# mLSTM heads of a hybrid decoder layer: norm products amid the gate projections, gate gains on ScalarE and gate times numerator ahead of the root, Sqrt table loaded ahead of the last squares

## Chip, cores and metric

One Trainium2 chip, the program on all 8 of its cores. The time is the device time of the slowest core in microseconds, the median of several runs. Each core computes 256 tokens of the prompt and a decoding sequence of 4 tokens, 260 columns in all, with no exchange between cores.

## What is computed

One decoder layer: an input projection, two token mixers side by side (4 mLSTM heads with a recurrent state, and sliding-window attention), an output projection, a layer norm, a gated feed-forward network, a second layer norm. All of it is in fp32. What matters here is the end of the mLSTM mixer:

```python
h = num / jnp.maximum(jnp.abs(den), jnp.exp(-m_row))[..., None]
...
h = h * lax.rsqrt(jnp.mean(h * h, -1, keepdims=True) + NORM_EPS)
h_ml = (h.reshape(B, L, ML_WIDTH) * ml_g * jax.nn.sigmoid(mo.astype(f32))).astype(x.dtype)
...
x = layer_norm(ALPHA * x + mix @ w_out, ln1_g, ln1_b)
```

The kernel folds divisor and norm into one factor. With d = max(den², exp(-2m)) and s = mean(num²) over the 128 rows of a head, a head's output is num · g · (1 + tanh(mo/2)) / sqrt(4·(s + eps·d)).

## The kernel before

Activations stand turned: features on the 128 partitions, tokens (260) along the free axis. Weights come in slabs of 128 output features, numbered as steps: 18 to 21 (`MO + h`) are the projections of the output gates, 22 to 29 (`WO`) the output projection, from 30 (`F1`) the feed-forward network. A product keeps fp32 precision with three passes: the slab is rounded on ScalarE (`whi`, L990 by way of `round_behind`), the rest is formed on GpSimd (L514, four pieces a slab up to step 24), and TensorE multiplies high by high, low by high, high by low (L663 to L665), 8 tiles of 3 matmuls a step. Up to three slabs are rounded ahead; a slab's place is free when the step three (rounded) or four (raw) before it is done, and ScalarE's and SyncE's queues wait for that in order. Steps use two PSUM accumulators in turn (`bank_free`): a step waits until the one two before it was taken out. Steps 22 and 23 are done as a pair, tile by tile, in the order of `MIX_ORDER` (4, 5, 6, 7, then 0 to 3): the window's four tiles first, then one tile for each head.

Every engine's order is written out by hand, with semaphores between. For head h:

- `head_sums(h)` (TensorE, L743) forms numerator (bank 2 or 3) and denominator (bank 6 or 7), ten matmuls in six kinds. From head 2 on it waits for `head_mixed`, since the banks are used in turn.
- `squares_of(h)` (ScalarE, L1073 and L1074) squares both; `heads_sq` counts the heads.
- `head_norm(h)` (TensorE, L765) averages the squared numerator over the partitions.
- `divisor(h)` (VectorE, L1389 and L1391) forms s + eps·d.
- `root_of(h)` (ScalarE, L1079) takes the root, which needs the Sqrt table.
- `scale_head(h)` (VectorE) takes the reciprocal (L1397) and multiplies the numerator (L1398).
- `mix_head(h)` (VectorE) forms (gate + 1)·g (L1406) and the product with it (L1407); it counts `head_mixed`.
- `round_mix(k)` (ScalarE, L990) and `split_mix(i)` (VectorE, L1412) give the two parts that the pair multiplies.

`open_gate(h)` (ScalarE, L1064) takes a gate out of its accumulator with a Tanh, but gate 2 with a copy; its Tanh comes later (L1236), beside that of gate 3. `load_table` is an activation of one column that brings a table in. TensorE calls, in order: sums 0, step 19, window values, norm 0, sums 1, step 20, norm 1, sums 2, step 21, norm 2, sums 3, then the pair with norm 3 ahead of its third tile (i = 2) and 9 matmuls of ones (`keep_warm(9)`, L803, 18 passes) ahead of its last.

Of the kernel before, what the change touches and what calls it, by code (L numbers as in the profile page):

```python
# [17 lines left out]
ALU = mybir.AluOpType  # L18
ACT = mybir.ActivationFunctionType
# [5 lines left out]
KD = D // P  # L25
# [3 lines left out]
T = OWN + DT  # L29
# [8 lines left out]
H = 4  # L38
# [21 lines left out]
MK, SK, SV, SQ, MV, MQ, MO, WO, F1 = 0, 4, 5, 6, 10, 14, 18, 22, 30  # L60
# [27 lines left out]
def last_slab(step):  # L88
# [9 lines left out]
SLOT_ORDER = [("new_kv", 0), ("decode_scores", 0), ("decode_probs", 0), ("decode_values", 0), ("v_tokens", 0), ("v_tokens", 1),  # L98
              ("scores", 0), ("v_tokens", 2), ("scores", 1), ("scores", 2), ("scores", 3)]

MIX_ORDER = (4, 5, 6, 7, 0, 1, 2, 3)
# [7 lines left out]
def slot(name, i=0):  # L109

    return SLOT_ORDER.index((name, i)) + 1
# [28 lines left out]
def bass_hymba_step(nc, io):  # L140
# [3 lines left out]
    def sem(name):  # L144
        return nc.alloc_semaphore(name)

    with ExitStack() as ctx:
        psum = ctx.enter_context(nc.psum_tensor("psum", [P, 8, 512], F32))
        bank = [psum[:, i] for i in range(8)]
# [12 lines left out]
        gml = a.sb("gml", [P, H])  # L162
# [53 lines left out]
        d = Store(nc, wkv_at, ring_at)  # L216
        kvh, kvl, kv_raw = [], [], []
        for n, width in (("k", KVW), ("v", VGW)):
# [7 lines left out]
        bias = dk.sb("bias", [P, 2, 8, SPAN])  # L226
# [9 lines left out]
        dsq = dv.sb("dsq", [P, 2, T])  # L236
# [11 lines left out]
        gate = e.sb("gate", [P, H, T])  # L248
# [3 lines left out]
        mix = e.sb("mix", [P, KD, T])  # L252
# [55 lines left out]
        slot_full, slot_taken = sem("slot_full"), sem("slot_taken")  # L308
        proj_taken, mo_taken = sem("proj_taken"), sem("mo_taken")
# [4 lines left out]
            "kw_done state_full state_taken own_turned own_ready rows_ready erows_ready u_turned u_taken".split())  # L314
        k_turned, k_tokens, rows_one, den_ready = (sem(n) for n in "k_turned k_tokens rows_one den_ready".split())
        exponents_ready, a_exp, fades_kept, qs_ready = sem("exponents_ready"), sem("a_exp"), sem("fades_kept"), sem("qs_ready")
        heads_full, heads_sq, ssq_full, sq_sum, head_root, late_gates, head_mixed = (
            sem(n) for n in "heads_full heads_sq ssq_full sq_sum head_root late_gates head_mixed".split())
        kw_own, upd_full, upd_done = sem("kw_own"), sem("upd_full"), sem("upd_done")
        (win_full, win_max, win_snk, win_exp, win_normed, win_turned, win_copied, win_out, win_mixed, sv_turned, sv_tokens) = (  # L320
            sem(n) for n in "win_full win_max win_snk win_exp win_normed win_turned win_copied win_out win_mixed sv_turned sv_tokens".split())
# [43 lines left out]
        def acc(step):  # L365
            if step in range(F1, F2):
                return psum[:, (step - F1) // 2 % 2 * 5 + (step - F1) % 2, 0:TG]
            return bank[step % 2][:, 0:TX if step in (SK, SV) else T]
# [19 lines left out]
        with nc.Block() as block:  # L388
# [204 lines left out]
            def _(pe):  # L593
# [97 lines left out]
                def projection(step, middle=None):  # L691
                    lo = 0 if step in (SK, SV) else W
                    product(step, xoh[:, :, lo:TX], xol[:, :, lo:TX], middle=middle)
# [66 lines left out]
                def head_norm(h):  # L760

                    pe.wait_ge(heads_sq, h + 1)
                    if h >= 2:
                        pe.wait_ge(head_mixed, h - 1)
                    pe.matmul(bank[4 + h % 2][:, 0:T], head_mean[:], nsq[:, h % 2], start=True, stop=True).then_inc(ssq_full, 1)  # L765
# [175 lines left out]
                pe.wait_ge(states_in, 16)  # L941
                pe.wait_ge(win_copied, 2 * len(stages))
                head_sums(0)
                projection(MO + 1)
                window_values(3)
                pe.wait_ge(slot_taken, len(SLOT_ORDER))
                head_norm(0)
                head_sums(1)
                projection(MO + 2)
                pe.wait_ge(win_mixed, len(stages))  # L950
                head_norm(1)
                head_sums(2)
                projection(MO + 3)
                head_norm(2)
                head_sums(3)

                def beside_heads(i):
# [6 lines left out]
                for step in range(WO + 2, F1):  # L964
# [4 lines left out]
                    if step - WO - 3 in range(3):  # L969

                        i = step - WO - 3
# [16 lines left out]
            def _(act):  # L988
                own = Ordered(act, act_own)
# [21 lines left out]
                def round_behind(step):  # L1011

                    round_slab(PLACE[step] + HI_SLOTS)
# [37 lines left out]
                def window_mix(i):  # L1051
                    c, pair = stages[i]
                    act.wait_ge(win_out, i + 1)
                    copy(mix[:, 4 + 2 * pair:6 + 2 * pair, c * P:c * P + P], bank[5][:, 0:SPAN].rearrange("p (r q) -> p r q", r=2)).then_inc(win_mixed, 1)

                def load_table(function):

                    nc.scalar.activation(table_call[:], one[:], function)

                def open_gate(h):  # L1060

                    slab_full(act, MO + h)
                    if h != 2:
                        nc.scalar.activation(gate[:, h], acc(MO + h), ACT.Tanh, scale=0.5).then_inc(mo_taken, 1)  # L1064
                    else:
                        copy(gate[:, h], acc(MO + h)).then_inc(mo_taken, 1)

                def squares_of(h):
                    act.wait_ge(heads_full, h + 1)
                    if h >= 2:  # L1070
                        act.wait_ge(ssq_full, h - 1)
                        act.wait_ge(head_mixed, h - 1)
                    nc.scalar.activation(nsq[:, h % 2], bank[2 + h % 2][:, 0:T], ACT.Square)  # L1073
                    nc.scalar.activation(dsq[:, h % 2], bank[6 + h % 2][:, 0:T], ACT.Square).then_inc(heads_sq, 1)  # L1074

                def root_of(h):

                    act.wait_ge(sq_sum, h + 1)
                    nc.scalar.activation(dsq[:, h % 2], dsq[:, h % 2], ACT.Sqrt, scale=4.0).then_inc(head_root, 1)  # L1079

                def round_mix(k):
                    copy(mixh[:, k], mix[:, k]).then_inc(mix_hi, 1)
# [133 lines left out]
                round_behind(MO + 1)  # L1216
                open_gate(1)
                window_mix(3)
                root_of(0)
                squares_of(1)  # L1220
                round_behind(MO + 2)
                open_gate(2)
                act.wait_ge(win_mixed, len(stages))
                act.wait_ge(slot_taken, slot("decode_values"))
                for k in MIX_ORDER[0:H]:
                    round_mix(k)
                root_of(1)
                squares_of(2)
                for k in MIX_ORDER[H:H + 2]:
                    act.wait_ge(head_mixed, k + 1)  # L1230
                    round_mix(k)
                root_of(2)
                round_behind(MO + 3)
                open_gate(3)
                act.wait_ge(mo_taken, H - 1)
                nc.scalar.activation(gate[:, 2], gate[:, 2], ACT.Tanh, scale=0.5).then_inc(late_gates, 1)  # L1236
                squares_of(3)
                load_table(ACT.Sqrt)
                root_of(3)
                for k in MIX_ORDER[H + 2:KD]:  # L1240
                    act.wait_ge(head_mixed, k + 1)
                    round_mix(k)
                act.wait_ge(gb_in, 64)
                copy(xgh[:, :, T:TG], gb[:, 0:2].rearrange("p i k -> p k i")).then_inc(gained_hi, 1)
                for step in range(WO, F1):
# [39 lines left out]
            def _(dve):  # L1285
# [97 lines left out]
                def divisor(h):  # L1383

                    d = dsq[:, h % 2]
                    dve.wait_ge(heads_sq, h + 1)
                    if h == 0:
                        dve.wait_ge(spread[2], 16)
                    own(nc.vector.tensor_tensor(d, d, em2[:, h], ALU.max))  # L1389
                    dve.wait_ge(ssq_full, h + 1)  # L1390
                    nc.vector.scalar_tensor_tensor(d, d, NORM_EPS, bank[4 + h % 2][:, 0:T], ALU.mult, ALU.add).then_inc(sq_sum, 1)  # L1391

                def scale_head(h):

                    d = dsq[:, h % 2]
                    dve.wait_ge(head_root, h + 1)
                    own(nc.vector.reciprocal(d, d))  # L1397
                    own(nc.vector.tensor_tensor(mix[:, h], bank[2 + h % 2][:, 0:T], d, ALU.mult))  # L1398

                def mix_head(h):  # L1400

                    if h < 2:
                        dve.wait_ge(mo_taken, h + 1)
                    else:
                        dve.wait_ge(late_gates, 1)
                    own(nc.vector.tensor_scalar(gate[:, h], gate[:, h], 1.0, gml[:, h:h + 1], ALU.add, ALU.mult))  # L1406
                    nc.vector.tensor_tensor(mix[:, h], mix[:, h], gate[:, h], ALU.mult).then_inc(head_mixed, 1)  # L1407

                def split_mix(i):
                    k = MIX_ORDER[i]  # L1410
                    dve.wait_ge(mix_hi, i + 1)
                    nc.vector.tensor_tensor(mixl[:, k], mix[:, k], mixh[:, k].bitcast(F32), ALU.subtract).then_inc(mix_split, 1)  # L1412
# [279 lines left out]
                sum_weights(3)  # L1692
                for h in range(2):
                    divisor(h)
                    scale_head(h)
                    mix_head(h)
                divisor(2)
                for i in range(H):
                    split_mix(i)
                scale_head(2)  # L1700
                split_mix(H)
                split_mix(H + 1)
                mix_head(2)
                divisor(3)
                split_mix(H + 2)
                scale_head(3)
# [168 lines left out]
```

## Time and profile before

| | |
|---|---|
| median of 3 runs | 542.29 us (541.35 to 544.93) |
| the profiled execution | 542.34 us |
| its span on the slowest core, core 0 | 540.6 us |
| spans of the eight cores | 534.0 to 540.6 us |
| TensorE busy | 515.1 us, 95% |
| VectorE, ScalarE, GpSimd busy | 299.8, 203.5, 177.5 us |
| the stretch of the heads, on core 0 | about 269 to 301 us |

The page gives busy times of the engines, the span in 40 slices and the chain of work that ended last. PE is TensorE, PEld its weight loads, DVE VectorE, ACT ScalarE, POOL GpSimd, SPq the queue of SyncE. L663 is line 663 of the kernel. PEclk is the granted clock of TensorE, 1.00 for 2.4 GHz and 0.50 for 1.2 GHz. In timelines, overlapping instructions of one line are merged with their count (x18).

### The profile page before, as it was taken

What the parts mean: (1) busy time and instruction counts of PE and PEld (TensorE: products, weight loads), DVE (VectorE), ACT (ScalarE), POOL (GpSimd) and SP (SyncE); (2) the same over time, 40 slices, a digit from 0 to 9 for tenths busy, and PEclk for the clock granted to TensorE, in tenths of its full rate; (3) what the DMA queues carried; (4) which work ended last, traced back from release to release, by engine and by line L of the source; (5) the groups of instructions that cost most, each with busy time, mean ns of one, the idle gap of its engine ahead of it and who ended that gap; (6) DMA issues with size and microseconds to landing.
All of it is one profiled execution on the core that took longest, in us unless ns stands there. A gap on an engine that the chain in (4) does not pass through costs nothing.

```text
span 540.6 us, 9317 instructions; the slowest of 8 cores (534.0 to 540.6 us)
## 1 busy us (share of the span) xinstructions
PE 515.1 (95%) x3798; PEld 484.2 (90%) x3798; DVE 299.8 (55%) x579; ACT 203.5 (38%) x336; POOL 177.5 (33%) x203
## 2 busy tenths in 40 slices
PE   9899999899999999999999998999999999999990
PEld 8798898888998899978888888999999999999980
DVE  3622210241212572476758697689897997556644
ACT  3602120221102322065456455345565645544422
POOL 0200000000000744045653483264655654443323
PEclk9999999999999999999999998999999999999996
DMA  7870235602310042335231553467756556566613
GB/s 217 279 193 9 79 40 79 146 11 80 118 40 1 0 143 95 88 125 162 79 113 55 163 158 104 118 176 199 202 180 192 172 182 186 157 175 181 184 55 79
DMA packets 26338, 67.79 MB, mean 125 GB/s; under 512 B 4156, under 2 KB 9240, under 8 KB 26168
## 3 DMA queue, kind: packets, MB, share of 16 engines
q1 hardware_dynamic: 26296, 67.20, 43.6%
q8 instruction: 30, 0.49, 0.4%
q14 instruction: 12, 0.10, 0.1%
HBM read 63.88 MB, written 3.44 MB: 125 GB/s over the span
## 4 chain that ended last, share of the span: by engine, by line
PE 81%; DVE 9%; DMA 3%; ACT 3%; issue 1%; SPq 1%; POOL 0%; ACTq 0%; DVEq 0%
PE psum L663 15%; PE psum L664 15%; PE psum L665 15%; PE psum L644 5%; PE psum L646 5%; PE psum L645 5%; PE psum L628 4%; PE psum L630 4%; PE psum L629 4%; PE psum L700 2%; DMA wkraw<-in_wK 2%; DVE dsq L1397 1%; DVE pw L1362 1%; DMA raw<-in_wO 1%; PE psum L796 1%
## 5 line engine op out<-in xcount | busy, mean ns | idle before, releaser
L514 POOL TENSOR_TENSOR wlo<-raw,whi 128x256 fp32r<-128x256 f32 x149 | 144.2, 985 | 319.9 <-ACT whi L990 319.8
L990 ACT ACTIVATE whi<-raw 128x1024 fp32r<-128x1024 f32 (+1 forms) x90 | 93.3, 1041 | 109.7 <-DMA raw<-in_wF 45.2
L663 PE MATMUL psum<-xgh,whi 128*128 128x262 f32 x352 | 101.1, 287 | 2.0 <-DVE xgl L1487 2.0
L664 PE MATMUL psum<-xgl,whi 128*128 128x262 f32 x352 | 100.6, 286 | 0.0
L665 PE MATMUL psum<-xgh,wlo 128*128 128x262 f32 x352 | 100.4, 285 | 0.0
L1512 DVE TENSOR_TENSOR wlo<-raw,whi 128x768 fp32r<-128x768 f32 (+1 forms) x73 | 76.2, 1046 | 40.4 <-ACT whi L990 40.1
L663 PEld LDWEIGHTS psum<-xgh,whi 128*128 128x128 f32 x352 | 67.2, 191 | 2.5 <-DVE xgl L1487 2.2
L664 PEld LDWEIGHTS psum<-xgl,whi 128*128 128x128 f32 x352 | 67.3, 191 | 0.0
L665 PEld LDWEIGHTS psum<-xgh,wlo 128*128 128x128 f32 x352 | 67.1, 191 | 0.0
L646 PE MATMUL psum<-wvh,xl 128*128 128x256 f32 x224 | 63.4, 283 | 0.0
L644 PE MATMUL psum<-wvh,xh 128*128 128x256 f32 x224 | 63.3, 283 | 0.0
L645 PE MATMUL psum<-wvl,xh 128*128 128x256 f32 x224 | 63.1, 282 | 0.0
L663 PE MATMUL psum<-hh,whi 128*128 128x260 f32 x176 | 50.1, 285 | 0.5 <-POOL wlo L514 0.5
L665 PE MATMUL psum<-hh,wlo 128*128 128x260 f32 x176 | 49.9, 283 | 0.0
L664 PE MATMUL psum<-hl,whi 128*128 128x260 f32 x176 | 49.7, 283 | 0.0
L628 PE MATMUL psum<-wkh,xh 128*128 128x512 f32 x112 | 44.7, 399 | 3.0 <-DVE wkl L1531 1.5
L630 PE MATMUL psum<-wkh,xl 128*128 128x512 f32 x112 | 44.3, 396 | 0.0
L629 PE MATMUL psum<-wkl,xh 128*128 128x512 f32 x112 | 44.3, 396 | 0.0
L1291 DVE TENSOR_TENSOR xl<-xraw,xh 128x512 fp32r<-128x512 f32 x28 | 17.8, 687 | 46.3 <-ACT xh L990 46.3
L1298 DVE COPY vs<-psum 128x256 f32<-128x256 f32 x26 | 9.8, 419 | 60.7 <-PE psum L646 60.7
L644 PEld LDWEIGHTS psum<-wvh,xh 128*128 128x128 f32 x224 | 42.3, 189 | 0.9 <-issue 0.6
L645 PEld LDWEIGHTS psum<-wvl,xh 128*128 128x128 f32 x224 | 42.2, 188 | 0.2
(326 smaller groups left out, 1066.7 us busy)
## 6 DMA issues: line engine op xcount, KB each, us to landing
raw<-in_wF SPq DMA_DIRECT2D x44, 512.0 KB, 4.5
raw<-in_w SPq DMA_DIRECT2D x16, 512.0 KB, 3.6
xraw<-in_xp SPq DMA_DIRECT2D x28, 256.0 KB, 4.9
raw<-in_wA SPq DMA_DIRECT2D x14, 512.0 KB, 3.9
raw<-in_wO SPq DMA_DIRECT2D x8, 512.0 KB, 3.6
raw<-in_w SPq DMA_DIRECT2D x8, 384.0 KB, 3.2
wvraw<-in_wV SPq DMA_DIRECT2D x4, 520.0 KB, 13.5
wkraw<-in_wK SPq DMA_DIRECT2D x4, 512.0 KB, 9.0
```

The source lines that it names most:

```text
L514: ins = nc.gpsimd.tensor_tensor(wlo[:, s % RAW_SLOTS, part], raw[:, s % RAW_SLOTS, part], whi[:, s % HI_SLOTS, part].bitcast(F32), ALU.sub ...
L628: pe.matmul(out[:], x[:, k, tok], kvh[0][:, k], start=(k == 0), stop=False)
L629: pe.matmul(out[:], x[:, k, tok], kvl[0][:, k], start=False, stop=False)
L630: last = pe.matmul(out[:], r[:, k, tok], kvh[0][:, k], start=False, stop=(k == KD - 1))
L644: pe.matmul(out, x[:, k, tok], kvh[1][:, k, cols], start=(k == 0), stop=False)
L645: pe.matmul(out, x[:, k, tok], kvl[1][:, k, cols], start=False, stop=False)
L646: last = pe.matmul(out, r[:, k, tok], kvh[1][:, k, cols], start=False, stop=(k == KD - 1))
L663: pe.matmul(out, a_hi, xhi[:, k], start=first, stop=False)
L664: pe.matmul(out, a_hi, xlo[:, k], start=False, stop=False)
L665: return pe.matmul(out, a_lo, xhi[:, k], start=False, stop=final)
L990: copy = lambda dst, src, scale=1.0: nc.scalar.activation(dst, src, ACT.Copy, scale=scale)
L1512: nc.vector.tensor_tensor(wlo[:, s % RAW_SLOTS, part], raw[:, s % RAW_SLOTS, part], whi[:, s % HI_SLOTS, part].bitcast(F32), ALU.subtract) ...
```

## The change

TensorE: the norm products of heads 0, 1 and 2 are issued in the middle of steps 19, 20 and 21 (ahead of tile 4) instead of behind them; two waits move ahead of the steps concerned. ScalarE: a new `gain_gate(h)` forms g·gate + g in place with one Identity activation whose scale and bias are columns in memory, in place of VectorE's L1406. For heads 0 and 1 it stands ahead of `root_of(0)`; for heads 2 and 3 behind the late Tanh and ahead of the Sqrt table load, which itself moves ahead of `squares_of(3)`. `root_of(1)` moves ahead of the slab of step 23 (`round_behind(MO + 2)`) and of gate 2; `squares_of(2)` ahead of the roundings of the window's tiles; the slab of step 24 (`round_behind(MO + 3)`) behind `squares_of(3)`. VectorE: `open_head(h)` multiplies numerator and gate before the root is there; `scale_head` keeps the reciprocal alone and `mix_head` one product. The splits are interleaved anew. The filler and the pair's order stay.

```diff
@@ -941,17 +941,14 @@
                 pe.wait_ge(states_in, 16)
                 pe.wait_ge(win_copied, 2 * len(stages))
                 head_sums(0)
-                projection(MO + 1)
+                pe.wait_ge(slot_taken, len(SLOT_ORDER))
+                projection(MO + 1, lambda: head_norm(0))
                 window_values(3)
-                pe.wait_ge(slot_taken, len(SLOT_ORDER))
-                head_norm(0)
                 head_sums(1)
-                projection(MO + 2)
                 pe.wait_ge(win_mixed, len(stages))
-                head_norm(1)
+                projection(MO + 2, lambda: head_norm(1))
                 head_sums(2)
-                projection(MO + 3)
-                head_norm(2)
+                projection(MO + 3, lambda: head_norm(2))
                 head_sums(3)
 
                 def beside_heads(i):
@@ -1064,6 +1061,16 @@
                         nc.scalar.activation(gate[:, h], acc(MO + h), ACT.Tanh, scale=0.5).then_inc(mo_taken, 1)
                     else:
                         copy(gate[:, h], acc(MO + h)).then_inc(mo_taken, 1)
+
+                def gain_gate(h):
+
+                    if h < 2:
+                        act.wait_ge(mo_taken, h + 1)
+                    elif h == 2:
+                        act.wait_ge(late_gates, 1)
+                    else:
+                        act.wait_ge(mo_taken, H)
+                    nc.scalar.activation(gate[:, h], gate[:, h], ACT.Identity, scale=gml[:, h:h + 1], bias=gml[:, h:h + 1]).then_inc(gates_gained, 1)
 
                 def squares_of(h):
                     act.wait_ge(heads_full, h + 1)
@@ -1216,30 +1223,36 @@
                 round_behind(MO + 1)
                 open_gate(1)
                 window_mix(3)
+                for h in range(2):
+                    gain_gate(h)
                 root_of(0)
                 squares_of(1)
+                root_of(1)
                 round_behind(MO + 2)
                 open_gate(2)
                 act.wait_ge(win_mixed, len(stages))
                 act.wait_ge(slot_taken, slot("decode_values"))
+                squares_of(2)
                 for k in MIX_ORDER[0:H]:
                     round_mix(k)
-                root_of(1)
-                squares_of(2)
-                for k in MIX_ORDER[H:H + 2]:
-                    act.wait_ge(head_mixed, k + 1)
-                    round_mix(k)
+                act.wait_ge(head_mixed, 1)
+                round_mix(0)
                 root_of(2)
-                round_behind(MO + 3)
+                act.wait_ge(head_mixed, 2)
+                round_mix(1)
                 open_gate(3)
                 act.wait_ge(mo_taken, H - 1)
                 nc.scalar.activation(gate[:, 2], gate[:, 2], ACT.Tanh, scale=0.5).then_inc(late_gates, 1)
+                for h in range(2, H):
+                    gain_gate(h)
+                load_table(ACT.Sqrt)
                 squares_of(3)
-                load_table(ACT.Sqrt)
+                round_behind(MO + 3)
+                act.wait_ge(head_mixed, 3)
+                round_mix(2)
                 root_of(3)
-                for k in MIX_ORDER[H + 2:KD]:
-                    act.wait_ge(head_mixed, k + 1)
-                    round_mix(k)
+                act.wait_ge(head_mixed, 4)
+                round_mix(3)
                 act.wait_ge(gb_in, 64)
                 copy(xgh[:, :, T:TG], gb[:, 0:2].rearrange("p i k -> p k i")).then_inc(gained_hi, 1)
                 for step in range(WO, F1):
@@ -1390,21 +1403,21 @@
                     dve.wait_ge(ssq_full, h + 1)
                     nc.vector.scalar_tensor_tensor(d, d, NORM_EPS, bank[4 + h % 2][:, 0:T], ALU.mult, ALU.add).then_inc(sq_sum, 1)
 
+                def open_head(h):
+
+                    dve.wait_ge(heads_sq, h + 1)
+                    dve.wait_ge(gates_gained, h + 1)
+                    own(nc.vector.tensor_tensor(mix[:, h], bank[2 + h % 2][:, 0:T], gate[:, h], ALU.mult))
+
                 def scale_head(h):
 
                     d = dsq[:, h % 2]
                     dve.wait_ge(head_root, h + 1)
                     own(nc.vector.reciprocal(d, d))
-                    own(nc.vector.tensor_tensor(mix[:, h], bank[2 + h % 2][:, 0:T], d, ALU.mult))
 
                 def mix_head(h):
 
-                    if h < 2:
-                        dve.wait_ge(mo_taken, h + 1)
-                    else:
-                        dve.wait_ge(late_gates, 1)
-                    own(nc.vector.tensor_scalar(gate[:, h], gate[:, h], 1.0, gml[:, h:h + 1], ALU.add, ALU.mult))
-                    nc.vector.tensor_tensor(mix[:, h], mix[:, h], gate[:, h], ALU.mult).then_inc(head_mixed, 1)
+                    nc.vector.tensor_tensor(mix[:, h], mix[:, h], dsq[:, h % 2], ALU.mult).then_inc(head_mixed, 1)
 
                 def split_mix(i):
                     k = MIX_ORDER[i]
@@ -1692,15 +1705,19 @@
                 sum_weights(3)
                 for h in range(2):
                     divisor(h)
+                    open_head(h)
                     scale_head(h)
                     mix_head(h)
+                for i in range(2):
+                    split_mix(i)
                 divisor(2)
-                for i in range(H):
+                for i in range(2, H + 1):
                     split_mix(i)
                 scale_head(2)
-                split_mix(H)
+                open_head(2)
+                mix_head(2)
                 split_mix(H + 1)
-                mix_head(2)
+                open_head(3)
                 divisor(3)
                 split_mix(H + 2)
                 scale_head(3)
```

## Rows read from the trace of the kernel before

**Rows 1.** The page, busy time of each engine.

```profile
PE 515.1 (95%) x3798; PEld 484.2 (90%) x3798; DVE 299.8 (55%) x579; ACT 203.5 (38%) x336; POOL 177.5 (33%) x203
```

**Rows 2.** Windows of core 0: span, then PE, PEld, DVE, ACT, POOL busy (x), PEclk, DMA.

```profile
290.00:301.00 11.00, 9.07 (x70) 8.42 (x68) 8.78 (x16) 5.34 (x12) 2.79 (x4) 1.00 0.01 3
```

**Rows 3.** The chain of waits in order of time: start us, us, what.

```profile
296.21 1.70 DVE dsq L1397
...
299.70 0.44 DVE mixl L1412
```

**Rows 4.** Timeline of TensorE: start us, us, instruction, [idle before <-releaser].

```profile
274.81 1.08 PE L796 MATMUL psum<-ptw,svtok 128*64 128x256 f32 x8
...
278.44 0.47 PE L663 MATMUL psum<-xoh,whi 128*128 128x260 f32 x1
...
281.48 0.60 PE L765 MATMUL psum<-nsq,head_mean 128*128 128x260 f32 x2
281.92 0.59 PE L751 MATMUL psum<-dcy,vtok 128*128 128x256 f32 x2
...
287.80 0.70 PE L751 MATMUL psum<-dcy,vtok 128*128 128x256 f32 x2
...
291.70 0.39 PE L663 MATMUL psum<-mixh,whi 128*128 128x260 f32 x1 [1.02 <-ACT gate L1064]
...
292.88 0.60 PE L765 MATMUL psum<-nsq,head_mean 128*128 128x260 f32 x2
...
297.11 2.17 PE L803 MATMUL psum<-ones 128*128 128x128 f32 x18
300.19 0.39 PE L663 MATMUL psum<-mixh,whi 128*128 128x260 f32 x1 [0.91 <-DVE mixl L1412]
```

**Rows 5.** Timeline of ScalarE, the same columns.

```profile
274.98 1.06 ACT L990 ACTIVATE whi<-raw 128x1024 fp32r<-128x1024 f32 x1 [2.25 <-PE psum L665]
...
276.60 1.28 ACT L1079 ACT_TABLE_LOAD   x1
277.90 0.42 ACT L1079 ACTIVATE dsq<-dsq 128x260 f32<-128x260 f32 x1
...
288.90 1.04 ACT L990 ACTIVATE whi<-raw 128x1024 fp32r<-128x1024 f32 x1
289.96 1.28 ACT L1064 ACT_TABLE_LOAD   x1
...
291.54 0.41 ACT L1236 ACTIVATE gate<-gate 128x260 f32<-128x260 f32 x1
...
292.12 0.39 ACT L1074 ACTIVATE dsq<-psum 128x260 f32<-128x260 f32 x1
```

**Rows 6.** ScalarE: the group of L1122, 340 to 470 us; then the timeline at 530.

```profile
L1122 ACT ACTIVATE x<-x,gb 128x260 f32<-128x260 f32 x8 | 4.7, 591 | 0.0
...
530.74 3.33 ACT L1116 ACTIVATE y<-z,gb 128x260 f32<-128x260 f32 x6 [2.64 <-DVE z L1471]
```

**Rows 7.** Timeline of VectorE, the same columns.

```profile
286.93 0.35 DVE L1406 TENSOR_SCALAR gate<-gate,gml 128x260 f32<-128x260 f32 x1
287.31 0.43 DVE L1407 TENSOR_TENSOR mix<-mix,gate 128x260 f32<-128x260 f32 x1
...
296.13 1.77 DVE L1397 RECIPROCAL dsq<-dsq 128x260 f32<-128x260 f32 x1
```

**Rows 8.** Windows 322 to 332: PE busy (x), PEclk, DMA share, GB/s; core 0, core 1.

```profile
322.00:332.00 10.00, 8.00 (x49) 0.83 0.33 107
...
322.00:332.00 10.00, 8.01 (x62) 1.00 0.42 135
```

**Rows 9.** The same in single microseconds, core 0: first and last of four.

```profile
326.00:327.00 1.00, 0.95 (x4) 0.52 0.00 0
...
329.00:330.00 1.00, 1.00 (x9) 0.78 0.72 283
```

**Rows 10.** Spans and mean granted clock: the median of die 0.

```profile
die 0 (median of its cores): 540.4 us, clock 0.988
```

More of the change, by code:

```diff
@@ L316, in bass_hymba_step @@
         exponents_ready, a_exp, fades_kept, qs_ready = sem("exponents_ready"), sem("a_exp"), sem("fades_kept"), sem("qs_ready")
-        heads_full, heads_sq, ssq_full, sq_sum, head_root, late_gates, head_mixed = (
-            sem(n) for n in "heads_full heads_sq ssq_full sq_sum head_root late_gates head_mixed".split())
+        heads_full, heads_sq, ssq_full, sq_sum, head_root, late_gates, gates_gained, head_mixed = (
+            sem(n) for n in "heads_full heads_sq ssq_full sq_sum head_root late_gates gates_gained head_mixed".split())
         kw_own, upd_full, upd_done = sem("kw_own"), sem("upd_full"), sem("upd_done")
```

## Prediction

> **What bounds the kernel now.** I read the views in this order: the busy times, the cores, the chain of waits, then each engine's timeline for the stretch that the diff touches. TensorE is busy for 95% of the span [rows 1], so anything done on another engine counts only where it makes TensorE wait. From 290 to 301 us TensorE is busy 9.07 of 11.00 us [rows 2]; this is the place to look. The chain of waits runs there through VectorE: a reciprocal of 1.70 us, then product, gate, product, a rounding on ScalarE, a split, and the last tile at 300.19 [rows 3]. That chain looks like 10 us to be won. The timeline of TensorE says otherwise [rows 4]: it waits 1.02 us before 291.70 (for the last gate, which frees the accumulator of step 23) and 0.91 us before 300.19 (for the last split), and some 0.2 us ahead of head 3's sums at 287.80 (for product 1). From 297.11 it runs `keep_warm`, 2.17 us of filler that the change keeps. So the chain can come forward by 10 us and the end by only about 2.1 us, the sum of these waits, and only if no new one appears. The question is therefore what TensorE waits for in the new order.
>
> What comes behind 300.19 hangs on the end of the pair of steps 22 and 23: the slabs for steps 26 and 27 are requested when these two free their slots, and the residual, centring and splits follow. I take any gain or loss at 300.19 through to the end, one for one.
>
> **Sum, first half (heads 0 and 1).** TensorE's work up to head 1's sums is only reordered: the norm product of head 0 moves from behind step 19 into it (0.46 us: 281.48 to 281.92 for that of head 1, and a small gap), so step 19 ends at 274.81 + 0.46 = 275.27, and head 1's sums still end at 278.44 [rows 4]. ScalarE rounds its slab behind step 19, so 0.46 us later than 274.98 [rows 5]: rounding from 275.44, gate 1, and the window copy to 276.58 + 0.46 = 277.04. New are two gains, Identity with a scale and a bias from memory. The trace has that form at 128x260: 0.59 us each, and six in 3.33 us, so 0.55 from start to start [rows 6]. The cheapest row that could stand for it is the Tanh from memory at 0.41 [rows 5]. I take 0.59, since the operands are the same. Gains end at 278.08, the load of the Sqrt table (1.28) at 279.38, root 0 (0.42) at 279.82, against 278.32 before. The two squares of head 1, which waited for TensorE's sums before, now follow root 0: 279.40 + 0.31 + 0.28 + 0.38 (the steps from start to start of such instructions, and the last one whole) = 280.37. TensorE reaches the middle of step 20 at 278.44 + 1.52 = 279.96 and now wants the norm product of head 1 there: **new wait 0.45 us**. Step 20 ends at 278.44 + 3.04 + 0.46 + 0.45 = 282.4.
>
> VectorE: gate times numerator (a product, 0.43 [rows 7]) now lies under the table load and costs nothing; uncovered it costs 0.43 a head. Reciprocal 0 runs 279.87 to 281.65, the remaining product to 282.12. Head 2's sums need it (`head_mixed`) and start at 282.4: 0.3 us of room. Divisor 1 ends at 282.93, root 1 at 283.39; ScalarE waits for it about 2 us with the slab of step 23 queued behind. That slab is rounded by 284.34, GpSimd's four pieces (2.8 us in the profile) end at 287.2, and step 23 needs them at 290.6: hidden by 3 us. Reciprocal 1 ends at 285.2, product 1 at 285.67, 2.1 us earlier than 287.31 + 0.43 [rows 7].
>
> **Second half (heads 2 and 3).** Head 2's sums run 282.4 to 284.5, its squares (0.4 behind, then 0.66) to 285.56, so the norm product in the middle of step 21, about 286.0, does not wait. Step 21 ends at 288.05. Product 1 (285.67) is there long before, so the 0.2 us wait at 287.80 is gone, and head 3's sums end at 290.2. Root 2 is given at 287.5 and done at 287.95, one rounding (to 288.26) follows, then the chain on ScalarE that decides. Before, it was: load 289.96, gate 3, gate 2, squares of head 3 ended at 292.12 + 0.39 = 292.51 [rows 5]. Now the slab's rounding (1.04) and the sums are off it, so the load starts at 288.27, but two gains and a second load come in front of the squares:
> 288.27 + 1.30 (load) + 0.28 (gate 3) + 0.43 (gate 2, whole, since the gain needs it) + 0.55 + 0.61 (gains) + 1.30 (load) + 0.11 (table call) + 0.28 + 0.38 (squares) = **293.51**. That is 1.0 us later than before although it starts 1.7 us earlier. Gate 3 is open at 289.96, so step 23 does not wait: the 1.02 us are gone. But TensorE does two tile pairs (1.44 us) from 290.2 and wants head 3's norm product at 291.65: **new wait 1.9 us**. The stall has moved from the gate to the squares.
>
> From the norm product to the filler is 297.11 - 292.88 = 4.23 us, of which 0.06 is a wait [rows 4]. New: 293.56 + 4.17 = 297.73, filler to 299.90. Does the last split hold this up? Product 2 at 291.8, divisor 3 to 294.83, root 3 to 295.3, the split before it, reciprocal (1.77, [rows 7]) to 297.1, product to 297.57, rounding 298.0, split 298.5. That is before 299.90, so TensorE's own order decides: the last tile starts at 299.90 instead of 300.19, **0.3 us earlier**. Waits check it: 0.2 + 1.02 + 0.91 + 0.2 of small gaps go, 0.45 + 1.9 come.
>
> The rounding of step 24's slab moves from 288.90 to 293.4, GpSimd is through with it at 297.3; step 24 starts at about 300.9, so 3.5 us cover it. No transfer is moved; the queue of the loads waits on the same ends of steps.
>
> Bounds. If the gains cost 0.41 and nothing of the table call shows, the four gains save 0.18 each, two on either half, and the squares of head 3 end at 293.1: gain 0.7. If the small gaps between ScalarE's instructions are 0.1 longer at each of the new ones: gain 0.
>
> **Two rules weighed.** ScalarE's load takes 1.28 us and the next instruction begins 0.02 us behind it (276.60, 277.90 in [rows 5]). The Trainium skill (ScalarE: Activation LUTs, section What ACT_TABLE_LOAD costs) puts a switch at about 2.66 us with a drain of 1.38; by that the squares of head 3 would end 1.38 us later and the kernel be 1.1 us slower; the trace does not bear the drain out. The same page (section Rules for kernel authors) sends additions and products to VectorE; here the gain takes 0.36 on VectorE [rows 7] and 0.59 on ScalarE, and left on VectorE the last squares would end 1.16 us sooner, by which the saving would be 1.4 us.
>
> **The rivals.**
> *A, the sum above:* 0.3 us less, 542.0.
> *B, slower: TensorE's clock falls at the new wait.* After the wait of 2.0 us at 326 us, the granted clock fell to 0.5 (1.2 GHz) in four of the eight cores (0, 2, 4, 7) and stayed at 1.00 in the others; of the eight rows those of cores 0 and 1 are shown, both busy for 8.0 of the same 10 us [rows 8]. In core 0 it was low for about 3.4 us (0.96 + 1 + 1 + 0.44, from the four rows 326 to 330) [rows 9]. After the waits of 1.02 and 0.91 us it stayed at 1.00 [rows 2]. A wait of 1.9 us is near the one that does it. Half speed for 3.4 us, while TensorE sets the pace, costs 1.7 us: 542.3 - 0.3 + 1.7 = 543.7. It decides from a wait of somewhere between 1.0 and 2.0 us, and the slowest of eight cores counts, and core 0's 540.6 stands beside a median of 540.4 for its die [rows 10]. Against it: it did not happen at half the cores even at 2.0, and the cores that did not drop at 326 have 1.7 us in hand.
> *C, the change does what it says:* the last tile follows the last split. This wants ScalarE's chain to be 1.4 us shorter than I sum, or the squares not to wait for the gains. Last tile at 298.5: 1.7 us less, 540.6. For it: the chain of waits runs all the way over VectorE [rows 3]. Against: the filler ends at 299.9 by TensorE's own count.
> *D, the gain needs a table of its own* behind Tanh: two more loads of 1.28, one in each half, both in front of squares that TensorE waits for: 2.6 us more, 544.6. Against: Identity runs under Sqrt and under Silu in this trace (L1116, L1122) with no idle time or load ahead of the latter [rows 6].
>
> **Numbers.** A 0.50, B 0.30, C 0.12, D 0.03, and 0.05 for what I haven't seen. The base is the profiled run, 542.34 with a span of 540.6 (1.7 us lie around it), beside a median of 542.29 of the runs; the sum is a difference and applies to either. Predicted 542.0. Below it C reaches to 540.6; above it B to 543.7. I leave out D and the outer part of each: 540.7 to 543.8. About 1% (5.4 us) is what a measurement can tell from no change; no rival reaches it: faster 0.01, same 0.97, slower 0.02.
>
> **What would show it.** In the profile after: the wait for the gate before step 23 gone; a wait of 0.3 to 0.6 us in the middle of step 20 and one of 1.6 to 2.0 us before head 3's norm product, both for ScalarE's squares; no wait before the last tile; last split 1.2 to 1.5 us ahead of it; two instructions of 0.59 us ahead of each table load. The sum is wrong if the last tile is still released by a split (C), if a load stands in front of a gain (D), or if the clock reads 0.5 around 294 (B).

## The result, and the profile after

The changed kernel takes 545.14 us (median of 16 runs), the kernel before, run beside it, 542.91: a ratio of 1.0043, interval 1.0031 to 1.0055. It is slower by 2.3 us. The forecast was 542.0 in a range up to 543.8. The rival "TensorE's clock falls at the new wait" is the one that came true, and on top of it the wait is longer than summed (2.17 us, not 1.9).

The changed kernel's slowest core is core 5. Its head 0 sums start at 271.27, against 269.54 in core 0 of the kernel before, so 1.73 us are to be taken off when its rows are held beside [rows 4, 5, 7]. First the windows over the stretch (PE busy, PEclk, DMA share, GB/s), then TensorE's timeline:

```profile
290.00:301.00 11.00, 8.37 (x47) 0.84 0.13 50
```

```profile
282.10 0.71 PE L765 MATMUL psum<-nsq,head_mean 128*128 128x260 f32 x2
...
284.08 0.59 PE L751 MATMUL psum<-dcy,vtok 128*128 128x256 f32 x2
...
287.79 0.60 PE L765 MATMUL psum<-nsq,head_mean 128*128 128x260 f32 x2
...
289.67 0.59 PE L751 MATMUL psum<-dcy,vtok 128*128 128x256 f32 x2
...
296.42 1.24 PE L765 MATMUL psum<-nsq,head_mean 128*128 128x260 f32 x2 [2.17 <-ACT dsq L1081]
...
302.08 2.17 PE L803 MATMUL psum<-ones 128*128 128x128 f32 x18
```

```profile
PE psum L663 <- ACT gate L1061: 0.5, 1, 0.5
```

TensorE is busy for 8.37 of 11 us (before 9.07, [rows 2]), and the clock is 0.84 there, which before was 1.00; moved by the 1.73 us, the window reads the same 8.37 and 0.84. The wait for the gate is down from 1.02 to 0.5, the one for the last split gone; new is 2.17 us before head 3's norm product. That product then takes 1.24 instead of 0.60, and from its start to the filler are 5.66 us instead of 4.23 [rows 4]. The clock by microseconds, core 5:

```profile
296.00:297.00 1.00, 0.58 (x1) 0.67 0.00 0
297.00:298.00 1.00, 1.00 (x5) 0.50 0.06 16
...
299.00:300.00 1.00, 1.00 (x7) 0.62 0.02 8
300.00:301.00 1.00, 1.00 (x10) 1.00 0.00 0
```

ScalarE and VectorE, same core:

```profile
277.18 1.06 ACT L987 ACTIVATE whi<-raw 128x1024 fp32r<-128x1024 f32 x1 [2.70 <-PE psum L665]
...
278.67 1.09 ACT L1073 ACTIVATE gate<-gate,gml 128x260 f32<-128x260 f32 x2
279.78 1.28 ACT L1086 ACT_TABLE_LOAD   x1
...
284.67 0.42 ACT L1086 ACTIVATE dsq<-dsq 128x260 f32<-128x260 f32 x1 [2.62 <-DVE dsq L1404]
...
290.43 0.42 ACT L1086 ACTIVATE dsq<-dsq 128x260 f32<-128x260 f32 x1 [1.56 <-DVE dsq L1404]
...
291.18 1.28 ACT L1061 ACT_TABLE_LOAD   x1
...
293.20 1.10 ACT L1073 ACTIVATE gate<-gate,gml 128x260 f32<-128x260 f32 x2
294.32 1.28 ACT L1055 ACT_TABLE_LOAD   x1
295.61 0.20 ACT L1055 ACTIVATE table_call<-one 128x1 f32<-128x1 f32 x1
...
295.99 0.38 ACT L1081 ACTIVATE dsq<-psum 128x260 f32<-128x260 f32 x1
```

```profile
279.37 0.43 DVE L1410 TENSOR_TENSOR mix<-psum,gate 128x260 f32<-128x260 f32 x1 [3.19 <-ACT gate L1073]
...
287.00 0.83 DVE L1420 TENSOR_TENSOR mix<-mix,dsq 128x260 f32<-128x260 f32 x1
287.76 1.84 DVE L1425 TENSOR_TENSOR mixl<-mix,mixh 128x260 fp32r<-128x260 f32 x2
...
289.97 0.42 DVE L1404 SCALAR_TENSOR_TENSOR dsq<-dsq,psum 128x260 f32<-128x260 f32 x1
```

```profile
278.31 2.79 POOL L514 TENSOR_TENSOR wlo<-raw,whi 128x256 fp32r<-128x256 f32 x4 [2.77 <-ACT whi L987]
286.11 3.20 POOL L514 TENSOR_TENSOR wlo<-raw,whi 128x256 fp32r<-128x256 f32 x4 [5.01 <-ACT whi L987]
```

The two pairs of gains (1.09 and 1.10 us) stand ahead of each table load, and the squares of head 3 end at 296.37, behind the second load. Product 1 (287.00) takes 0.83 us and two splits 1.84, where 0.43 and 0.77 were due; GpSimd works from 286.11 on. The trace of the kernel before had this already; in its core 0 two splits beside GpSimd took 1.36 us:

```profile
292.09 1.36 DVE L1412 TENSOR_TENSOR mixl<-mix,mixh 128x260 fp32r<-128x260 f32 x2
```

```profile
290.02 2.79 POOL L514 TENSOR_TENSOR wlo<-raw,whi 128x256 fp32r<-128x256 f32 x4 [4.33 <-ACT whi L990]
```

In core 1 of the changed kernel the clock stayed up. There the tile behind the filler starts 1.93 us after the filler's first pass, not 2.17, as the rows of matmuls overlap by a little:

```profile
298.22 2.17 PE L803 MATMUL psum<-ones 128*128 128x128 f32 x18
300.15 0.36 PE L663 MATMUL psum<-mixh,whi 128*128 128x260 f32 x1
```

For all that follows I use one measure, free of where a core starts: from the start of head 0's sums (the first matmul of L751) to the start of the pair's last tile (the first matmul behind the filler). In the kernel before it is 300.19 - 269.54 = 30.65 in all eight cores. Within one kernel it differs by 0.1 us at most between cores whose clock stays up.

| kernel | sums 0 to norm 3 | to the last tile | cores whose clock fell in between | ratio to before (interval) |
|---|---|---|---|---|
| before | 23.35 | 30.65 | 0 of 8 | 1 |
| changed | 25.13 | 32.5 to 32.7; core 1: 31.21 | 7 of 8 | 1.0043 (1.0031 to 1.0055) |
| changed, again | 25.14 | 32.5 to 32.75 | 8 of 8 | 1.0054 (1.0035 to 1.0072) |
| GpSimd held | 23.98 | 30.05 | 0 | 559.12 beside 560.51 us |
| filler in the wait | 25.14 | 31.2 | 0 | 560.92 beside 560.51 us |
| the same, again | 25.15 | 31.2 | 0 | 1.0010 (0.9997 to 1.0023) |
| load behind squares | 23.62 | 30.36 | 0 | 560.47 beside 560.51 us |
| gains on VectorE | 23.01 | 29.08 | 0 | 0.9984 (0.9967 to 1.0001) |
| before, norms 0 to 2 amid | 23.83 | 31.12 | 0 | 562.56 beside 560.51 us |
| before, norms 1, 2 amid | 23.83 | 31.12 | 0 | 1.0003 (0.9989 to 1.0017) |
| before, norms 0, 2 amid | 23.36 | 30.66 | 0 | 0.9999 (0.9985 to 1.0012) |
| before, load ahead | 24.55 | 31.0; core 2: 32.17 | 1 | 1.0021 (1.0005 to 1.0037) |
| reordered | 22.23 | 28.2 | 0 | 0.9959 (0.9940 to 0.9977) |
| reordered, less filler | 22.23 | 28.03 | 0 | 0.9962 (0.9943 to 0.9980) |

Four rows give medians without a ratio: on the chip of these runs the granted clock read 0.81 from about 360 us on in every kernel, so their times decide nothing, while the stretch of the heads ends ahead of that and its rows hold.

### The profile page after: what moved, and what is told of

Read it like the earlier page. It is cut to its first block, busy times and chain, and to the rows that moved or that the text cites. A ratio compares the mean times of both kernels' runs of the same rounds, so it can differ in the third digit from the quotient of the medians.

```text
span 543.1 us, 9318 instructions; the slowest of 8 cores (536.8 to 543.1 us)
## 1 busy us (share of the span) xinstructions
PE 517.1 (95%) x3798; PEld 486.2 (90%) x3798; DVE 299.9 (55%) x575; ACT 204.7 (38%) x340; POOL 180.5 (33%) x203
## 4 chain that ended last, share of the span: by engine, by line
PE 76%; DMA 8%; DVE 8%; ACT 4%; issue 1%; SPq 1%; POOL 0%; ACTq 0%; DVEq 0%
PE psum L663 15%; PE psum L664 14%; PE psum L665 14%; PE psum L644 4%; PE psum L646 4%; PE psum L645 4%; DMA xraw<-in_xp 4%; PE psum L628 4%; PE psum L630 4%; PE psum L629 4%; PE psum L700 2%; DMA wkraw<-in_wK 2%; ACT whi L987 1%; DVE pw L1375 1%; DMA raw<-in_w 1%
## 5 line engine op out<-in xcount | busy, mean ns | idle before, releaser
L514 POOL TENSOR_TENSOR wlo<-raw,whi 128x256 fp32r<-128x256 f32 x149 | 146.3, 1000 | 320.4 <-ACT whi L987 319.9
L1525 DVE TENSOR_TENSOR wlo<-raw,whi 128x768 fp32r<-128x768 f32 (+1 forms) x73 | 78.5, 1077 | 40.8 <-ACT whi L987 40.5
```

The lines of the kernel that those rows point to most:

```text
L514: ins = nc.gpsimd.tensor_tensor(wlo[:, s % RAW_SLOTS, part], raw[:, s % RAW_SLOTS, part], whi[:, s % HI_SLOTS, part].bitcast(F32), ALU.sub ...
L1525: nc.vector.tensor_tensor(wlo[:, s % RAW_SLOTS, part], raw[:, s % RAW_SLOTS, part], whi[:, s % HI_SLOTS, part].bitcast(F32), ALU.subtract) ...
```

## The experiments

**GpSimd held.** The changed kernel, with

```diff
+                    if step == WO + 1:
+                        pool.wait_ge(sq_sum, 3)
```

> The changed kernel, with GpSimd held until VectorE has given divisor 2 before it forms the low part of step 23's slab. In the changed kernel product 1 takes 0.83 us and the first two splits 0.92 each while GpSimd works on that slab, and 0.42 and 0.36 elsewhere. Theory (VectorE is slowed by GpSimd's work beside it): they fall to about 0.43 and 0.35, root 2 comes 1.2 us sooner, TensorE's wait before head 3's norm product shrinks from 2.17 to about 1.5 us; the last tile of the pair starts 30.3 us after head 0's sums where the clock stays up (before 30.65, changed 33.0) and 31.8 where it falls; ratio to before 1.000 to 1.002. Rival (ScalarE's order alone makes root 2 late): durations may fall, but root 2 and the wait of 2.17 stay, ratio 1.004.

VectorE in core 0 (head 0's sums at 273.64), GpSimd, and the wait that is left:

```profile
289.37 0.43 DVE L1422 TENSOR_TENSOR mix<-mix,dsq 128x260 f32<-128x260 f32 x1
290.02 0.77 DVE L1427 TENSOR_TENSOR mixl<-mix,mixh 128x260 fp32r<-128x260 f32 x2 [0.22 <-ACT mixh L989]
...
291.17 0.42 DVE L1406 SCALAR_TENSOR_TENSOR dsq<-dsq,psum 128x260 f32<-128x260 f32 x1
291.51 2.17 DVE L1427 TENSOR_TENSOR mixl<-mix,mixh 128x260 fp32r<-128x260 f32 x3
```

```profile
291.74 3.22 POOL L516 TENSOR_TENSOR wlo<-raw,whi 128x256 fp32r<-128x256 f32 x4 [8.27 <-DVE dsq L1406]
```

```profile
297.62 0.71 PE L767 MATMUL psum<-nsq,head_mean 128*128 128x260 f32 x2 [1.18 <-ACT dsq L1083]
```

Product 1 is back at 0.43 and the two splits at 0.77 together. The operation that gives root 2 its input starts 291.17 - 273.64 = 17.53 us after the sums, in the changed kernel 289.97 - 271.27 = 18.70: 1.17 us sooner. The three splits beside GpSimd's new place (291.74) take 2.17 now, where the changed kernel had 1.10, so the slowing went with GpSimd. The last tile comes at 30.05 (30.3 expected; the 33.0 given there for the changed kernel should read 32.7). The theory holds: without the slowing, and with the clock up in both, the last tile comes 1.15 us sooner (31.2 to 30.05). Ahead of step 23's first tile TensorE now waits 0.3 us for GpSimd's held work, in place of 0.5 for the gate. The wait of 1.18 us brought the clock down in no core.

**Filler in the wait.** The changed kernel, with

```diff
                     if i == 2:
+                        keep_warm(8, bank[6])
                         head_norm(3)
```

> The changed kernel, with 8 matmuls of ones (16 passes, about 1.9 us) ahead of head 3's norm product, inside the wait of 2.17 us. No other work moves. Theory (the clock that falls in this wait is most of the loss): the idle time falls under 0.6 us, the granted clock stays at 1.00 in the stretch of the heads in all cores, the norm product starts when it did, and the last tile 1.5 us sooner, 31.5 us after head 0's sums; time about 1.5 us under the changed kernel, ratio to before 1.0015. Rival (the loss is the wait itself, the low clock is hidden by the wait for the last split): ratio stays 1.004.

> The same kernel as the one with filler in the wait (the changed kernel with 8 matmuls of ones ahead of head 3's norm product), for its time beside more runs; the first look gave the interval, 31.2 us with the clock up in all cores, but its times could not be told from those of before. Theory: 31.2 us again and no fall in the stretch, so 1.5 us under the changed kernel; ratio to before 1.000 to 1.003, since the interval is 0.55 us over before's. Rival (more matmuls only move the fall elsewhere): the clock falls in the stretch, or the ratio is 1.004 again.

The second of the two, core 6:

```profile
294.88 1.95 PE L803 MATMUL psum<-ones 128*128 128x128 f32 x16
297.22 0.71 PE L765 MATMUL psum<-nsq,head_mean 128*128 128x260 f32 x2 [0.39 <-ACT dsq L1082]
```

The norm product starts 25.15 us after the sums, exactly as without the filler, so nothing ahead of it moved. But it takes 0.71 instead of 1.24, the clock stays up in all eight cores of both runs, and the last tile is at 31.2 instead of 32.7. So the low clock costs 1.5 us, and 0.55 us are left as loss without it. The ratio says the same: 1.0010, where the changed kernel has 1.0043 and 1.0054.

**The changed kernel again.**

> The changed kernel itself, unaltered, on the chip of the runs beside it, so that they can be compared with it. Theory: the last tile of the pair starts 31.2 us after head 0's sums in cores whose clock stays up, and 32.7 in cores where it falls behind the wait of 2.17 us, which is most of them; ratio to before 1.003 to 1.005. Rival (the fall in seven of eight cores was a chance of one run): it falls in at most half of the cores here.

The clock fell in 8 of 8 cores, 15 of 16 with the first run. In this place, after a wait of 2.17 us, it is the rule.

**The load behind the squares**, the changed kernel with

```diff
-                load_table(ACT.Sqrt)
                 squares_of(3)
+                load_table(ACT.Sqrt)
```

> The changed kernel, with the Sqrt table load back behind the squares of head 3, where it was before. Theory (the load in front of the squares is what TensorE waits for): the wait before head 3's norm product falls from 2.17 to about 0.7 us, the clock stays at 1.00, root 3 is not later, since the load ends while TensorE and VectorE make divisor 3; last tile about 30.0 us after head 0's sums, ratio to before 0.999. Rival (the gains or the late root 2 are the cause): the wait stays above 1.5 us, ratio 1.003 or more. By the change's own reason for the move, root 3 would now wait for its table and the last split be late by up to 1.3 us.

```profile
PE psum L765 <- ACT dsq L1081: 0.7, 1, 0.7
PE psum L663 <- DVE mixl L1425: 0.2, 1, 0.2
```

Norm product 1.5 us sooner, no fall of the clock, last tile at 30.36: the load in front of the squares costs the changed kernel 0.85 us by itself and, by way of the clock, 2.3. The expectation was 0.36 us too good; 0.17 of it is a wait for the last split, the rest I did not trace. The move's own aim, a root 3 that finds its table, is worth that little.

**Gains on VectorE**, the changed kernel without `gain_gate`, and in `open_head`

```diff
-                    dve.wait_ge(gates_gained, h + 1)
+                    if h < 2:
+                        dve.wait_ge(mo_taken, h + 1)
...
+                    own(nc.vector.tensor_scalar(gate[:, h], gate[:, h], 1.0, gml[:, h:h + 1], ALU.add, ALU.mult))
```

> The changed kernel, but VectorE forms the gains (one operation of 0.36 us ahead of gate times numerator), not ScalarE; all else as changed. Theory (the two gains of 0.55 to 0.6 us each on ScalarE are half of what delays the squares): no wait amid step 20, root 0 comes 1.1 us sooner, the squares of head 3 at least 1.1 us sooner, the wait before its norm product falls from 2.17 to under 1.3 us and the clock stays up; last tile 29.4 to 30.2 us after head 0's sums. Rival (VectorE was the engine that needed relief): product 1 and divisor 2 come later by the 0.36 us, and the last tile over 31 us.

ScalarE, VectorE and the wait, core 3 (sums at 271.23):

```profile
290.13 1.28 ACT L1061 ACT_TABLE_LOAD   x1
...
292.14 1.28 ACT L1055 ACT_TABLE_LOAD   x1
...
293.81 0.38 ACT L1081 ACTIVATE dsq<-psum 128x260 f32<-128x260 f32 x1
```

```profile
286.18 0.61 DVE L1421 TENSOR_TENSOR mix<-mix,dsq 128x260 f32<-128x260 f32 x1
287.23 1.32 DVE L1426 TENSOR_TENSOR mixl<-mix,mixh 128x260 fp32r<-128x260 f32 x2 [0.44 <-ACT mixh L987]
```

```profile
PE psum L765 <- ACT dsq L1081: 1.0, 1, 1.0
```

The strongest single run: last tile at 29.08, sooner than the 29.4 to 30.2 expected and 1.6 us sooner than in the kernel before. No wait amid step 20; the second chain starts at 290.13 - 271.23 = 18.90 instead of 19.91, the squares end 1.1 us sooner again for the gains that aren't in it. VectorE has the time for its four operations of 0.36 us. Not all of the first 1.0 us is the gains' own time: product 1 and two splits still run beside GpSimd, but less of them does, 0.61 and 1.32 us against 0.83 and 1.84. So without this one part the change is a gain at the last tile. The ratio, 0.9984, points the same way but reaches 1.0001.

The savings of these runs (1.15 without GpSimd beside VectorE, 0.85 without the load in front, 2.1 without the gains, all with the clock up) do not add up: each shortens the same wait. The gains on VectorE together with one of the other two were not run.

**Norm products amid the steps, alone**, put into the kernel before: all three, then heads 1 and 2, then heads 0 and 2.

```diff
-                projection(MO + 2)
                 pe.wait_ge(win_mixed, len(stages))
-                head_norm(1)
+                projection(MO + 2, lambda: head_norm(1))
```

> The kernel before, with TensorE's part of the change alone: the norm products of heads 0 to 2 in the middle of steps 19, 20 and 21. Theory (the loss is in ScalarE's part; this part only moves work, since the squares are ready by then): no wait at the norm products, head 3's sums still wait for product 1, ratio 1.000. Rival (norm products amid the projections make TensorE wait for the squares, as in the middle of step 20 of the changed kernel): ratio 1.001 to 1.002.

> The kernel before, with the norm products of heads 1 and 2 amid steps 20 and 21, but that of head 0 behind step 19 as it was. With all three amid, the last tile came 31.12 us after head 0's sums, against 30.65 before. Theory (the product amid step 19 makes that step end 0.46 us later, and with it the rounding, the gate, the root and all that follows on ScalarE and VectorE): 30.65 again. Rival (the loss of 0.47 lies in the products of heads 1 and 2, which end steps 20 and 21 later): 31.1.

> The kernel before, with the norm products of heads 0 and 2 amid their steps, that of head 1 behind step 20 as it was. With all three amid, and with heads 1 and 2 amid, the last tile came 31.12 us after head 0's sums; ScalarE then rounds its slab behind step 20 0.46 us later, and root 1 is queued behind it. Theory (that is the whole loss): 30.65 as before. Rival (the product amid step 21 costs it): 31.1.

31.12, 31.12 and 30.66. My expectation of no loss failed in the first, my reason for it (step 19) in the second, and the third settled it: only head 1's product amid step 20 costs. ScalarE's slab behind step 20, with product 1 amid (core 5 of the second) and behind (core 4 of the third):

```profile
282.40 1.06 ACT L988 ACTIVATE whi<-raw 128x1024 fp32r<-128x1024 f32 x1 [2.70 <-PE psum L665]
```

```profile
282.60 1.06 ACT L988 ACTIVATE whi<-raw 128x1024 fp32r<-128x1024 f32 x1 [2.25 <-PE psum L665]
```

It waits 2.70 us for step 20 instead of 2.25, and in the kernel before root 1 is queued behind this rounding, the gate and four more; root 1 starts 15.15 us after head 0's sums instead of 14.68, and the whole chain moves with it. In the changed kernel root 1 stands ahead of the slab; that it pays nothing there is argued from the order, not run.

**The load ahead, alone**, in the kernel before:

```diff
+                load_table(ACT.Sqrt)
                 squares_of(3)
-                load_table(ACT.Sqrt)
```

> The kernel before, with the Sqrt table load ahead of the squares of head 3, as in the change, and nothing else. Theory (the load makes TensorE wait 0.7 us for the squares, but VectorE's divisor and the root then find the table there): norm product 24.4 us after head 0's sums (before 23.35), last tile 30.8 to 30.9 (before 30.65), the clock stays up, since the wait before the gate (1.0) and this one (about 0.7) are both short; ratio 1.000. Rival (two waits so close bring the clock down): it falls behind 24 us in some cores and the last tile is at 32.

Core 2, the clock by microseconds, and the waits:

```profile
288.00:289.00 1.00, 0.27 (x3) 1.00 0.00 0
...
290.00:291.00 1.00, 0.64 (x6) 1.00 0.00 0
291.00:292.00 1.00, 0.33 (x1) 0.92 0.00 0
292.00:293.00 1.00, 1.00 (x4) 0.50 0.06 16
```

```profile
PE psum L765 <- ACT dsq L1074: 1.0, 1, 1.0
PE psum L663 <- ACT gate L1064: 1.0, 1, 1.0
```

Last tile at 31.0, 0.35 us late, as the theory has it within 0.1. But in core 2 the clock fell and the last tile came at 32.17: two waits of 1.0 us, 1.4 us of work between them, do in one core of eight what neither does alone. The wait for the squares is longer than the 0.7 expected, and the time is up by 0.2% (1.0005 to 1.0037), where none was expected. Rival and theory each got a part.

**Reordered**, the changed kernel with norm product 0 behind step 19; gains 0 and 1 behind root 0 and the squares of head 1; head 0's gate times numerator behind its reciprocal; GpSimd held; and

```diff
-                for h in range(2, H):
-                    gain_gate(h)
+                gain_gate(2)
+                squares_of(3)
+                gain_gate(3)
                 load_table(ACT.Sqrt)
-                squares_of(3)
-                round_behind(MO + 3)
                 act.wait_ge(head_mixed, 3)
                 round_mix(2)
                 root_of(3)
+                round_behind(MO + 3)
```

> The changed kernel, mended by what the other runs show: norm product 0 behind step 19 as before; gains 0 and 1 behind root 0 and the squares of head 1, with VectorE's product behind the reciprocal for head 0; GpSimd held until divisor 2; of the second half, gain 2, squares 3, gain 3, Sqrt load, root 3 in this order, and step 24's slab behind root 3. Theory (TensorE waits only for the squares, and these hang on what ScalarE puts in front of them): no wait over 0.5 us in the stretch, no fall of the clock, last tile 28.3 us after head 0's sums, ratio to before 0.994 to 0.997. Rival (VectorE's chain, not ScalarE's order, sets the end): 30 us or more, ratio 1.000.

> As the reordered kernel, with 4 filler matmuls ahead of the last tile instead of 9 (about 1.2 us less). Theory (the filler, not the last split, is what the last tile follows there): last tile 27.3 us after head 0's sums, with a wait of under 0.5 us for the last split, and the clock stays up; ratio 0.992 to 0.996. Rival (the last split is later than summed): the wait before the last tile grows to 1.2 us and nothing is won.

TensorE's waits in the second of the two, core 3:

```profile
PE psum L665 <- DVE mixl L1428: 0.7, 1, 0.7
PE psum L665 <- POOL wlo L516: 0.3, 1, 0.3
```

The first comes at 28.2 us where 28.3 were summed, with no wait for the squares: 2.2 us faster than the kernel before by the ratio (0.9959), faster than both. With five filler matmuls fewer the last tile comes only 0.17 us sooner, since the last split is then waited for (0.7): the expected 27.3 was wrong, my sum had the last split 0.7 us too early. The ratio is the same within its interval, 0.9962. Both kernels change several things at once, so they show that the losses can be undone, not what each part is worth.

## Why the prediction was wrong, point by point

- *First half.* Right to 0.1 us. With 1.73 off: norm product 1 at 280.37 (summed 280.42), head 2's sums at 282.35 (282.4), root 1 at 282.94 (282.97), the squares of head 2 ending at 285.60 (285.56). Only the wait amid step 20 was 0.3 us, not 0.45: the half step ahead of it takes 1.63 us, not 1.52.
- *Product 1 and the splits.* This is the term of the sum that failed. I took 0.43 and 0.35 for operations that read two operands from SBUF, from rows in which GpSimd was idle, though I had worked out in the same paragraph that GpSimd would be at step 23's slab from 284.4 to 287.2. They took 0.83 and 0.92, and the row at 292.09 of the kernel before, two splits in 1.36, could have said so. Root 2 came at 288.70 instead of 287.53, and with it the table load, the gate (a wait of 0.5 where I had none) and the squares.
- *ScalarE's second chain.* Its length was right: from the load to the end of the squares 296.37 - 291.18 = 5.19 us, summed 5.24. Its start was late by 1.2.
- *The last tile.* Summed 0.3 us sooner than before; without the fall of the clock it is 31.21 - 30.65 = 0.56 later. Of the difference, 0.85, the norm product is 1.13 (25.15 for a summed 24.02), which is the slowed VectorE: with GpSimd held it starts at 23.98. The other way go 0.28: from the norm product to the last tile are 6.06 us, not 4.17 + 2.17, mostly because the filler holds the tile back for 1.93 and not 2.17. So one error hid a part of the other. The check of the waits did not bear the sum out either: 2.33 go, 2.35 come, which is no gain, not 0.3.
- *The choice between A and B.* I held B at 0.30 and took A. The wait of 2.17 us brings the clock down in 15 of 16 cores, for about 3.4 us; it costs 1.5 (summed 1.7). 0.56 + 1.5 = 2.05 us later at the last tile; measured 2.3 in time. B's mechanism was right. Its chance was set too low, from a wait at step 30 that brings the clock down less often, and it started from the same wrong base of 0.3 sooner.
- *C*, that the last split sets the end, did not come true; it does so only in the kernel with less filler (0.7 us of waiting) and, by 0.17, in the one with the load behind the squares. *D* fell: no load stands in front of a gain.
- *The rule on products.* I wrote that with the gains left on VectorE 1.4 us would be saved; with the gains there the last tile is 1.57 us sooner than before. That the two are so close is in part luck: the working counted only the two gains of the second half and no slowing by GpSimd, and both missed. The Trainium skill (ScalarE: Activation LUTs, section Rules for kernel authors) sends such work to VectorE, and here the runs agree.
- *Norm products amid the steps.* I wrote that TensorE's work is only reordered, and counted the 0.46 us by which step 19 ends later; that row came as summed (277.18 - 1.73 = 275.45, summed 275.44). What I did not see is that head 1's product alone, in the kernel before, costs 0.47 us through step 20's slab. What the three cost inside the changed kernel was not run by itself.

## What to carry to other kernels

When work moves to a less busy engine, look at what stands behind it in that engine's queue: ScalarE was busy 38% of the span, and still four operations of 0.6 us there cost 2.1 us (31.2 against 29.08), because the roots and the squares that TensorE waits for were queued behind them. Take durations for a new place from rows in which the same neighbours run. And price a wait of TensorE near 2 us with its clock: here one of 2.17 us costs 3.7, while filler in the same wait brings it back to 2.2.

## What the runs showed of the hardware

- VectorE beside GpSimd: a product of two operands in SBUF takes 0.43 us alone and 0.83 with GpSimd at work, a split 0.35 to 0.42 and up to 0.96. Held until later, GpSimd slows the splits there instead. Gate times numerator, one operand of which is in PSUM, took 0.43 at 279.37 with GpSimd busy from 278.31. The Trainium skill (GPSIMD Engine Reference, section 1. Specifications) says that GpSimd shares its SBUF interfaces with VectorE, with contention for instructions with two SBUF inputs. The rows agree. It speaks against a product 1 that falls beside GpSimd's work on step 23's slab, and I had not weighed it.
- TensorE's clock: in the stretch of the heads, 2.17 us of waiting, 15 of 16 cores fell; one wait of 1.2 us or less, none; two waits of 1.0 close together, 1 of 8. The wait of 2.0 us at the start of step 30, the same in every kernel, brought it down in 4 cores of 8 before, 6 in the changed kernel, 8 in its repetition, 2 with the gains on VectorE, 1 with norms 1 and 2 amid. What decides that was not tried. From there to the end a core takes about 200.0 us where it fell and about 198.5 where it did not, so it moves a core's span by 1.5 us, and some of the times compared above with it.
- A second load of the Sqrt table costs its 1.28 us and nothing behind it: 294.32 + 1.28 = 295.60, and the table call starts at 295.61, like the root behind the load in [rows 5].
